# The beginning of a fused two-block kernel: inputs laid out in long runs, two modulation units split between VectorE and TensorE, rows scaled by ScalarE

**Profiler page.** One profiled execution on the slowest core, in us unless ns is written; L12 is line 12 of the kernel. 1 busy time (PEld: TensorE's weight loads), 2 busy tenths in 40 slices (PEclk: granted clock), 3 DMA queues, 4 the chain that ended last, 5 costly groups with the idle time before them and its releaser, 6 DMA issues.

```text
span 1532.6 us, 17693 instructions
## 1 busy us (share of the span) xinstructions
PE 1384.0 (90%) x6714; PEld 700.3 (46%) x6714; DVE 685.9 (45%) x1323; ACT 356.0 (23%) x778; POOL 139.4 (9%) x251
## 2 busy tenths in 40 slices
PE   4999999999999999999999989978996968769795
PEld 2444444555464444664654445455543324233342
DVE  4675524884266723322599945264121112111125
ACT  2433204653220253430500055110000000000001
POOL 3000000010100000000300000013110101011013
PEclk9999999999999999999999989989998989889898
DMA  9773135008276741003334223269999999999995
GB/s 339 268 246 122 55 110 126 5 1 306 68 254 223 245 164 56 0 1 110 137 110 145 75 110 136 85 232 381 413 409 418 419 418 416 416 419 420 423 425 206
DMA packets 86303, 341.53 MB, mean 223 GB/s; under 512 B 10664, under 2 KB 16601, under 8 KB 73545
## 3 DMA queue, kind: packets, MB, share of 16 engines
q1 hardware_dynamic: 73840, 313.54, 52.7%
q0 software_dynamic: 7584, 17.14, 3.8%
q10 hardware_dynamic: 4792, 9.70, 1.8%
HBM read 323.34 MB, written 23.53 MB: 226 GB/s over the span
## 4 chain that ended last, share of the span: by engine, by line
PE 69%; DMA 14%; DVE 10%; issue 3%; ACT 2%; POOL 1%; DVEq 0%; SPq 0%; POOLq 0%; ACTq 0%
PE score_banks L735 14%; PE bank L746 13%; DMA slots<-in_w_exp_up 11%; PE score_banks L1227 9%; PE score_banks L746 5%; PE bank L1254 5%; PE bank L719 3%; PE bank L953 3%; PE bank L908 2%; PE bank L1055 2%; PE score_banks L1241 2%; PE score_banks L1046 2%; DVE bufD L2097 2%; PE score_banks L965 1%; PE bank L969 1%
## 5 line engine op out<-in xcount | busy, mean ns | idle before, releaser
L735 PE MATMUL score_banks<-slots 128*128 128x512 f32 (+1 forms) x584 | 243.3, 574 | 3.0 <-PE score_banks L735 1.5
L1227 PE MATMUL score_banks<-slots,norm_row 128*64 128x512 f32 (+1 forms) x672 | 151.3, 627 | 44.7 <-DMA slots<-in_w_exp_up 44.5
L746 PE MATMUL bank<-slots 128*128 128x512 f32 x416 | 183.2, 594 | 2.2 <-PE bank L746 0.9
L735 PEld LDWEIGHTS score_banks<-slots 128*128 128x128 f32 x584 | 110.4, 191 | 129.6 <-issue 126.8
L2587 DVE TENSOR_TENSOR mix<-probsT,score_banks 128x256 f32<-128x256 f32 (+1 forms) x39 | 14.4, 370 | 280.4 <-ACT probsT L1701 280.4
L1254 PE MATMUL bank<-slots,mix 128*64 128x512 f32 (+1 forms) x864 | 116.9, 481 | 11.5 <-issue 9.5
L746 PEld LDWEIGHTS bank<-slots 128*128 128x128 f32 x416 | 77.5, 190 | 96.6 <-issue 95.0
L1227 PEld LDWEIGHTS score_banks<-slots,norm_row 128*64 128x64 f32 (+1 forms) x672 | 51.0, 147 | 139.2 <-issue 138.2
L1701 ACT ACTIVATE probsT<-score_banks 128x256 f32<-128x256 f32 (+1 forms) x39 | 13.4, 343 | 431.9 <-PE score_banks L1227 371.3
L746 PE MATMUL score_banks<-slots 128*128 128x512 f32 (+1 forms) x256 | 95.2, 527 | 0.3 <-PE score_banks L746 0.3
L2474 DVE SCALAR_TENSOR_TENSOR bufD<-slots,col,bufD 128x512 f32<-128x512 f32 x120 | 80.5, 745 | 0.4
(11 more groups left out here) (383 smaller groups left out, 1809.0 us busy)
## 6 DMA issues: line engine op xcount, KB each, us to landing
slots<-in_w_exp_down SPq DMA_DIRECT2D x32, 2048.0 KB, 33.8
slots<-in_w_exp_gate SPq DMA_DIRECT2D x32, 2048.0 KB, 27.2
slots<-in_w_exp_up SPq DMA_DIRECT2D x32, 2048.0 KB, 32.3
slots<-in_w_in SPq DMA_DIRECT2D x16, 2048.0 KB, 9.0
slots<-in_w_mod SPq DMA_DIRECT2D x24, 1024.0 KB, 5.2
slots<-in_ada_w SPq DMA_DIRECT2D x18, 1024.0 KB, 6.5
slots<-in_w_out SPq DMA_DIRECT2D x6, 2048.0 KB, 8.2
slots<-in_ada_w SPq DMA_DIRECT2D x3, 2048.0 KB, 20.5
```

The lines of the kernel that those rows point to most:

```text
L735: last = mm(bank[:, cols], w[:, k, lo:lo + P], src[:, k, cols], start=(k == 0), stop=(k == kts - 1))
L746: last = mm(bank[:, 0:cols], features_k[:, t * P:(t + 1) * P], rhs(k), start=(k == 0), stop=(k == kts - 1))
L1227: last = mm(out, rows[:, k, :], e_gu[it.p][:, :, k, c * pc.ff:(c + 1) * pc.ff], start=(k == 0), stop=(k == KT - 1))
```

**Starting point.**

- device time, median of 3 (lowest to highest): 1530.45 us (1530.29 to 1532.44)
- the profiled execution: its time, its span: 1534.45 us, 1532.6 us
- its mean granted TensorE clock: 0.967
- TensorE busy: 1384.0 us, 90% of the span
- VectorE busy, ScalarE busy: 685.9 us (45%), 356.0 us (23%)
- shares of the chain that ended last: PE 69%, DMA 14%, DVE 10%, ACT 2%
- 0 to 14.3 us: DMA engines 0.84 busy, 308 GB/s; TensorE idle
- 14.3 to 32.1 us: DMA engines full, 380 GB/s
- 32.1 to 45.4 us: DMA engines full, 342 GB/s; PE busy 11.02 us, DVE 10.71 us
- 45.4 to 73.0 us: PE busy 27.60 of 27.60 us; DMA engines 0.70 busy

**Computes.**

```python
shift, scale, gate = _modulation(c, ada_w[i], ada_b[i])   # silu(c) @ ada_w + ada_b, in three parts
h = _rmsnorm(x, norm_g[i]) * (1.0 + scale) + shift        # x * rsqrt(mean(x*x) + eps) * g
# i == 0: differential attention, which begins with h @ w_in0 (1024 x 4096)
```

**Modification.** The inputs `x` and `ada_w0` are handed over in an order in which what one partition reads of a unit lies in one run of 16 KB; `c`, `c_2` and the small vectors of table R1 become columns of the constants, the tables R2 and R3 one input by feature, so that their transposes on TensorE go. `x` is loaded by SyncE ahead of the weights. Unit 1 is halved: VectorE weighs rows 0 to 3, TensorE takes rows 4 to 7 with the weight as stationary operand (sixteen products with one column); unit 3 likewise, with VectorE on its second half. The two parts are added by VectorE (`take_halves`). The fold of unit 1 stands in the middle of VectorE's pass over unit 2. ScalarE scales the rows; of the eight affine blocks VectorE takes five. TensorE runs 30 small products once the constants are there.

```diff
 # inputs
-    given["constants"] = constants()
+    given["x"] = np.ascontiguousarray(given["x"].reshape(TT, P, D).transpose(1, 0, 2))
+    given["ada_w0"] = np.ascontiguousarray(given["ada_w0"].reshape(P, KT, 3 * D // W, W).transpose(2, 0, 1, 3))
+    given["constants"] = constants(given)
+    given["features"] = np.ascontiguousarray(np.concatenate([by_feature(given, R2), given["conv_w_2"].reshape(R3_ROWS, P).T], axis=1))
...
+            if kind == "ada0":
+                return a["ada_w0"][u]
...
         def _(sp):
+            sp.dma_start(x[:, :, :], a["x"]).then_inc(s_xin, 16)
...
 # TensorE
+            def half_unit(bank, rows, first):
                 for j in range(4):
-                    last = mm(bank[:, j:j + 1], mod_acc(1)[0:1, j * P:(j + 1) * P], ones[0:1, 0:1], start=True, stop=True)
-                last.then_inc(dve_filled, 1)
-                reduced[0] += 1
+                    for k in range(4):
+                        last = mm(bank[:, j:j + 1], rows[:, k, j * P:(j + 1) * P], silu_c[:, first + k:first + k + 1],
+                                  start=(k == 0), stop=(k == 3))
+                return last
...
-            table_columns(0, R1_ROWS)
-            reduce_columns()
-            row_unit()
+            pe.wait_ge(s_first, 16)
+            stay_warm(30)
             pe.wait_ge(xn_ready, TT)
             for k in range(KT):
                 transposes(act_banks, act_filled, [C_tok[:, t, k * P:(k + 1) * P] for t in range(TT)])
-            reduce_columns()
+            bank0, bank1 = dve_banks.claim(pe), dve_banks.claim(pe)
+            reduce_columns(bank0)
+            pe.wait_ge(silu_ready, 1)
+            pe.wait_ge(w_in[1], unit_arrival(1))
+            half_unit(bank1, unit_view(1)[:, 4:8], 4)
+            reduce_columns(bank1, 4)
             stay_warm(6)
-            reduce_columns()
+            bank2, bank3 = dve_banks.claim(pe), dve_banks.claim(pe)
+            pe.wait_ge(mod_in[0], 16)
+            half_unit(bank3, mod_half[0], 0).then_inc(mod_used, 1)
+            stay_warm(4)
+            reduce_columns(bank2)
+            stay_warm(6)
+            reduce_columns(bank3, 4)
             stay_warm(13)
...
-                if u == 0:
-                    pe.wait_ge(s_in, N_REST * 16)
-                    bank = act_banks.claim(pe)
-                    nc.tensor.transpose(bank[:, 0:R2_ROWS], bufD[0:R2_ROWS, P:2 * P], ident[0:R2_ROWS, 0:R2_ROWS])
-                    nc.tensor.transpose(bank[:, P:P + R3_ROWS], bufD[0:R3_ROWS, 2 * P:3 * P], ident[0:R3_ROWS, 0:R3_ROWS])\
-                        .then_inc(act_filled, 1)
...
 # ScalarE
-            act.wait_ge(s_c, 32)
+            act.wait_ge(s_first, 16)
             fn(silu_c[:, :], silu_c[:, :], ACT.Silu).then_inc(silu_ready, 1)
             act.wait_ge(s_xin, 16)
             for t in range(TT):
                 fn(C_tok[:, t, :], x[:, t, :], ACT.Square, accum_out=ss[:, t:t + 1]).then_inc(squares_ready, 1)
-            table_column(col1, R1_ROWS)
...
+            act.wait_ge(rstd_ready, 1)
+            for t in range(TT):
+                fn(C_tok[:, t, :], x[:, t, :], ACT.Copy, scale=ss[:, t:t + 1]).then_inc(xn_ready, 1)
             for k in range(KT):
                 bank = act_banks.take(act)
                 fn(hT[:, k, :], bank[:, :], ACT.Copy).then_inc(act_freed, 1)
...
-            for k in range(0, KT, 2):
+            for k in (0, 2, 4):
                 steps(fn(hT[:, k, :], hT[:, k, :], ACT.Identity, bias=mods[0][:, k:k + 1], scale=aff[0][:, k:k + 1]))
...
 # VectorE
+            def weigh_second_unit():
+                dve.wait_ge(w_in[1], unit_arrival(1))
+                for k in range(4):
+                    chain(weigh_rows(1, k, unit_view(1)[:, k, :]))
+                dve.sem_inc(mod_summed, 1)
+            def weigh_third_unit(halfway):
+                dve.wait_ge(w_in[2], unit_arrival(2))
+                dve.wait_ge(mod_reduced, 1)
+                for k in range(KT):
+                    if k == 4:
+                        halfway()
+                    chain(weigh_rows(2, k, unit_view(2)[:, k, :]))
+                dve.sem_inc(mod_summed, 1)
+            def weigh_fourth_unit():
+                dve.wait_ge(mod_in[1], 16)
+                dve.wait_ge(mod_reduced, 2)
+                for k in range(4, KT):
+                    chain(weigh_rows(3, k, mod_half[1][:, k - 4, :], first=4))
+                dve.sem_inc(mod_summed, 1)
...
+            def take_halves(n, layer, u, bias_col):
+                bank = dve_banks.take(dve)
+                part = mods[layer][:, 4 * u:4 * u + 4]
+                chain(v.tensor_tensor(part, bank[:, 0:4], col1[:, bias_col + 4 * u:bias_col + 4 * u + 4], ALU.add))
+                v.tensor_tensor(part, bank[:, 4:8], part, ALU.add).then_inc(dve_freed, 1)
...
-            weigh_unit(0)
+            weigh_first_unit()
             dve.sem_inc(unit_used, 1)
-            scale_x(0)
-            dve.wait_ge(act_freed, 1)
+            weigh_second_unit()
             take_columns(0, 0, 0, R1["ada_b0"])
-            weigh_unit(2)
-            take_columns(1, 0, 1, R1["ada_b0"])
-            dve.sem_inc(unit_used, 2)
-            weigh(3)
+            def second_unit_done():
+                take_halves(1, 0, 1, R1["ada_b0"])
+                dve.sem_inc(unit_used, 1)
+            weigh_third_unit(second_unit_done)
+            dve.sem_inc(unit_used, 1)
+            weigh_fourth_unit()
             take_columns(2, 0, 2, R1["ada_b0"])
-            take_columns(3, 0, 3, R1["ada_b0"])
+            take_halves(3, 0, 3, R1["ada_b0"])
...
-            for k in range(1, KT, 2):
+            for k in (1, 3, 5, 6, 7):
                 steps(v.tensor_scalar(hT[:, k, :], hT[:, k, :], aff[0][:, k:k + 1], mods[0][:, k:k + 1], ALU.mult, ALU.add))
```

More of the change, by code:

```diff
@@ L82 @@
 K_ORDER = K_TOKEN + TT
-K_COLS = K_ORDER + 5
+K_C = K_ORDER + 5
+K_COL1 = K_C + 2 * D // P
+K_COLS = K_COL1 + R1_ROWS
 NOWHERE = 65536.0
@@ L194, in fused_kernel @@
         probsT = sb("probsT", [P, 2, W])
-        col1 = sb("col1", [P, R1_ROWS])
+        col1, silu_c = k_sb[:, K_COL1:K_COLS], k_sb[:, K_C:K_COL1]
         col2 = sb("col2", [P, R2_ROWS])
@@ L201, in fused_kernel @@
         b_router = sb("b_router", [P, GROUPS + EXPERTS])
-        silu_c = sb("silu_c", [P, 16])
         mods = [sb(f"mods{i}", [P, 16]) for i in range(4)]
@@ L290, in mod_acc @@
             return buf[:, lo + n % 2 * W:lo + (n % 2 + 1) * W]
[L292 to L300, removed]
-        def table_loads():
[L304 to L310, removed]
+        def table_loads():
+            loads = [(col2[:, :], a["features"][:, 0:R2_ROWS]), (col3[:, :], a["features"][:, R2_ROWS:])]
             for n, name in enumerate(("lam_q1", "lam_k1", "lam_q2", "lam_k2")):
@@ L320, in table_loads @@
             return loads
-        N_TABLE1 = len(R1)
-        N_REST = len(table_loads()) - N_TABLE1
-        s_c = sem("c_loaded")
+        N_TABLES = len(table_loads())
         s_first = sem("constants_loaded")
-        s_table = sem("first_table_loaded")
+        s_positions = sem("positions_loaded")
         s_in = sem("other_inputs_loaded")
@@ L334, in fused_kernel @@
         mod_in = [sem(f"mod_half_loaded{i}") for i in range(2)]
-        row_copied = sem("second_unit_row_copied")
         mod_used, mod_summed, mod_reduced = sem("mod_half_used"), sem("mod_unit_summed"), sem("mod_unit_reduced")
@@ L408, in source @@
         def source(kind, u):
-            if kind in ("ada0", "ada1"):
-                w = a["ada_w0" if kind == "ada0" else "ada_w1"]
+            if kind == "ada0":
+                return a["ada_w0"][u]
+            if kind == "ada1":
+                w = a["ada_w1"]
                 return w[:, u * W:(u + 1) * W].rearrange("(p k) n -> p k n", p=P)
@@ L696, in every_8th, with reduce_columns @@
                 return row.rearrange("p (q k) -> p k q", k=KT)[:, k, :]
-            def reduce_columns():
+            def reduce_columns(bank=None, at=0):
                 n = reduced[0]
-                pe.wait_ge(mod_summed, summed(n))
-                bank = dve_banks.claim(pe)
+                pe.wait_ge(mod_summed, n + 1)
+                bank = dve_banks.claim(pe) if bank is None else bank
                 for j in range(4):
-                    last = mm(bank[:, j:j + 1], mod_acc(n)[:, j * P:(j + 1) * P], ones[:, 0:1], start=True, stop=True)
+                    last = mm(bank[:, at + j:at + j + 1], mod_acc(n)[:, j * P:(j + 1) * P], ones[:, 0:1], start=True, stop=True)
                 last.then_inc(dve_filled, 1)
@@ L865, in stay_warm @@
                     mm(psum[5][:, 0:P], ident, ones, start=True, stop=True)
-            def table_columns(col, n):
-                bank = act_banks.claim(pe)
-                nc.tensor.transpose(bank[:, 0:n], bufD[0:n, col:col + P], ident[0:n, 0:n]).then_inc(act_filled, 1)
-            pe.wait_ge(s_first, 32)
-            pe.wait_ge(s_table, N_TABLE1 * 16)
-            table_columns(0, R1_ROWS)
-            reduce_columns()
```

(69 more changed lines are left out.)

**Effect.** Slower: a run takes 0.57% more time than it did.

| | kernel before | changed kernel |
|---|---|---|
| device time, median (lowest to highest) | 1533.05 us (1530.29 to 1535.1) | 1542.78 us (1537.87 to 1546.7) |
| ratio to the kernel before, 95% interval | 1 | 1.0057 (1.0041 to 1.0073) |
| the profiled execution: time, span | 1534.45 us, 1532.6 us | 1540.11 us, 1538.4 us |
| first large product starts at | 45.37 us | 52.25 us |

The changed kernel is slower: 0.0057 of 1533 us is 8.7 us, the interval 6.3 to 11.2 us. It was forecast at 1524.7 us, 5.75 us under the 1530.45 us known before the change.

The account below looks back on a forecast made before the run. One chain of weight arrival, VectorE and TensorE work was taken to set the time until the first large product at 45.37 us; its new steps ended at 39.9, 5.5 us earlier, plus some tenths from table transposes: 1524.7 us, range 1520.5 to 1529.5.

Parts of the forecast that it names:

- The second unit's 9.74 us on TensorE: Before the first large product: TensorE's 9.74 us on the second weight unit, with a one-column stationary operand, leaves the chain.
- The first weights land at 14.25 us as before, x alone by 8.8: Loads at the beginning: first weight unit still at 14.25 us; x, read first from about 2.5 us, in by 8.8.
- Scaling: ScalarE's four passes over the rows: start at 16.1 us, 1.06 us each, end at 20.4.
- the first column sum: On TensorE behind the eight transposed blocks, which end near 25 us: first column sums come at 25.5 us.
- VectorE's third unit ends at 32.2 us, its half of the fourth at 35.0: VectorE's weighing after the first column sums: third unit with a fold inside 6.6 us, half of the fourth 2.8.
- Sums, folds and coefficients take 2.3 us more, to 37.3: After VectorE's half of the fourth unit ends at 35.0 us: sums, folds and affine coefficients, 2.3 us.
- Five affine passes, 2.6 us: VectorE's last step before the first large product: five passes near 0.5 us each, from 37.3 to 39.9 us.
- The first weight of the large product: Load for the first large product: in by about 37 us at near 390 GB/s, close but not last.
- What the beginning saves or loses goes through to the end: From 45.37 us on TensorE works almost without a gap, so whatever the beginning saves should move the rest forward.
- The strongest way to a slower kernel: TensorE idles after warming, low clock: 32 transposes and 48 column products cost 9.4 us more, 1534 us; slower: chance 0.05.

**Why the prediction was wrong.**

The main cause of the slower kernel is TensorE's clock. In the changed kernel the granted clock is 0.5 (1.2 GHz) from 31 to about 48 us, and the change had just put TensorE's work, in program order, onto the path there: two half units (16 products each, one column wide), the sums over partitions (column sums) and 16 warming products between them. With half units that stream 128 columns in place of one, and the idle 3.6 us before the transposes filled with 15 more warming products, the clock stays at 1.00, the first large product starts at 44.11 us and not at 52.25, and the ratio to the kernel before is 0.9988 (0.9979 to 0.9998) and not 1.0057 (1.0041 to 1.0073): 0.0069 of 1533 us, 10.6 us, and 8.1 of them are seen directly in the start of the first large product. The same work, timed at both clocks, comes to about that: the second half unit took 6.83 us and takes 3.74 with the clock up, the 16 warming products 7.88 and 4.22, the last three column sums 4.45 and 2.85. The one-column products are the larger part: widened alone, they brought the ratio to 1.0001; the idle stretch filled alone left it at 1.0043.

The clock is not all of the miss. With it up, the first large product starts 1.26 us before the 45.37 of the kernel before, where 5.5 us had been forecast: 4.2 us are lost ahead of it, most of them to a later x (1.74 us at the first column sum) and to a wait for work of TensorE that the forecast put at nothing (1.31 us).

Point by point:

- *The second unit's 9.74 us on TensorE leave the chain.* They did. What took their place was not in the sum: two half units of 16 products, 3.7 us each at the high clock, and the warming products between them (4.2 us for 16), all in program order with the column sums that VectorE waits for.
- *The first weights land at 14.25 us as before, x alone by 8.8.* The weights came at 16.23 us; x now goes ahead of them in SyncE's queue, but no run puts that order back alone. x had landed at 10.1 us (issued at 0.84, 9.3 us to landing), and the squares began at 10.48, behind the activation of the condition, which waited for the constants until 10.36. Scaling ended at 22.66 us, forecast 20.4, and the first column sum was taken at 27.24, forecast 25.5. The late x set this, and not the late weights: VectorE was through with the first unit and its half of the second at 25.46 and waited 1.78 us for the sum, which TensorE takes behind the transposes.
- *VectorE's third unit ends at 32.2 us, its half of the fourth at 35.0.* They ended at 35.92 and 39.33 us: 4.3 us late, 1.74 of them from the later first sum and 1.74 from a wait in the middle of the third unit for the second unit's sums, which TensorE had to make first and for which the forecast had no time. Most of this stays at the high clock: 38.67 us, with a wait of 1.31, in the kernel with wide half units and the filled stretch.
- *Sums, folds and coefficients take 2.3 us more, to 37.3.* This is the step that failed. The forecast took TensorE as ready when VectorE had weighed everything. From 39.33 us VectorE's coefficients took until 49.57, 10.2 us: TensorE was still in the second half unit, until 41.4 us, and had ten warming products and two column sums to do behind it, in program order and at the low clock. In the kernel where the clock stays up the same step took 2.8 us (38.67 to 41.43). Of the 12.35 us between the forecast start (39.9) and the measured one, 7.9 were lost here, 4.3 ahead of it.
- *Five affine passes, 2.6 us.* Right: 2.68 from the coefficients to the first large product. The first weight of the large product was not last, as forecast; ScalarE's and VectorE's blocks were.
- *What the beginning saves or loses goes through to the end.* Right in kind: 6.88 us at the first large product, 6.64 at the next stage (169.60 us). The times say 8.7 (6.3 to 11.2); the profiled execution was the second shortest of six, and had the highest mean clock of them (0.966, the others 0.957 to 0.963). No trace shows whether the others lost more in the beginning or later. Later stages move single executions too: of the kernel without the 16 warming products, the profiled one started its first large product 6.41 us later than the kernel before and ended only 1.5 us later. So a start is read from a profile, and the total from the times.
- *The strongest way to a slower kernel: TensorE idles after the warming products and falls to the low clock, 1534 us.* The mechanism was of the right kind and the trigger the lesser one: with half units of 128 columns and the stretch unfilled the clock did fall in it (transposes in 6.29 us, not 3.71), but the fall in the changed kernel's profile came with TensorE fully busy. The price, 9.4 us, was misread: the eight entries in 1.87 us are four products, since a float32 product shows as two entries, so 48 column products at the low clock cost twice what was put down, and the whole about 15 us (an estimate from the same rows); the warming products were not in it. A chance of 0.05 was far too low for a kernel that hands small products to TensorE in a beginning that everything waits for.

The Trainium skill, page "TensorE: Matmul & The Clock Gate", Part 1, says that a monitor of the engine's busy-ness gates the clock: "the default state is throttled, and activity releases the throttle." The idle stretch agrees, by the 0.50 from 22.7 to 27 us after 3.82 idle us in the kernel with widened half units alone. The fall at 31 us does not follow from it as the page puts it: the profile shows PE busy 4.00 of 4.00 us ahead of it and 3.70 of 3.70 us while it falls. Here the measurement decides.

**What to carry to other kernels.**

Work moved to TensorE as products of one column looks free in the profile of the engine that gave it up; look at the granted clock of the stretch where it lands, and if it falls, try a wider moving operand: here 16 products with a 128x128 stationary operand took 3.74 to 3.82 us with 128 columns and 3.71 with one. When a serial step leaves a chain, list in program order everything that the next engine has to do before the step that is waited for, warming products too, and price it at both levels of the clock. When a price per product is taken from a timeline, see how many entries a product has there. And ask what a load put ahead in a queue does to those behind it: here the first weights came 2.0 us later (16.23 and not 14.25).

**What the runs showed of the hardware that was not expected.**

- TensorE fell to 1.2 GHz while busy all the time: after column sums and a half unit of one-column products from 26.25 to 31 us, in the changed kernel. With the idle stretch filled, so that TensorE worked without a pause from 10.4 us on, it fell likewise, rose behind six warming products of 128 columns, and fell again behind the second half unit. With the half units 128 columns wide it did not; the same 16 products took 3.7 to 3.8 us either way at the high clock.
- The clock also fell around idle stretches: 3.82 us ahead of the transposes in the kernel with half units of 128 columns, and, in kernels without the 16 warming products, 2.41 us ahead of the transposes (5.38 us for these in place of 3.71) and 2.07 us ahead of the last column sum (0.50 from 41.4 to 45 us). In the changed kernel's profile 3.64 idle us passed without one.
- The granted clock in the records is not the whole story. In the kernel before it reads 1.00 from 20.4 to 22.3 us, where eight small entries took 1.87 us (0.234 each), and later ones took 0.95. The Trainium skill, page "TensorE: Matmul & The Clock Gate", Part 1, warns that the clock's events in a trn2 trace have been seen to be unreliable; these rows agree. Here the lengths of like products were the check.
- Loads in runs of 16 KB moved 427 GB/s from 14 to 19 us, against 388 from 10 to 20 us in the kernel before with runs of 2 KB for the weights. No run changes the length of the runs alone, so that this is the cause is not shown; and the first weights came later all the same (16.23 us).
